# A hybrid SSM and attention layer on eight cores: rows of angles and decays spread by products with ones in place of a store and broadcast loads

**Profile.** One profiled execution on the slowest core, in us unless ns is written; L12 is line 12 of the kernel. 1 busy time (PEld: TensorE's weight loads), 2 busy tenths in 40 slices (PEclk: granted clock), 3 DMA queues, 4 the chain that ended last, 5 costly groups with the idle time before them and its releaser, 6 DMA issues. The chain is left out here.

```text
span 502.9 us, 5885 instructions; the slowest of 8 cores (489.6 to 502.9 us)
## 1 busy us (share of the span) xinstructions
PE 427.1 (85%) x2099; PEld 298.3 (59%) x2099; DVE 335.5 (67%) x533; ACT 245.9 (49%) x423; POOL 145.7 (29%) x158
## 2 busy tenths in 40 slices
PE   0999958799999899889594998999889995399994
PEld 0878846678888678668441473665476763244442
DVE  1825367878745788976837588796787652949552
ACT  3667166478765444321235434536235578387221
POOL 0005000703336232387699800091000133100000
PEclk9999979989999999999987998999899758599999
DMA  7989587786977512040292135062322338000052
GB/s 171 351 269 241 131 243 166 203 243 236 268 239 229 189 42 85 0 168 0 84 87 83 17 60 186 0 94 86 105 45 46 67 116 308 26 1 0 1 171 80
DMA packets 30868, 64.63 MB, mean 129 GB/s; under 512 B 14984, under 2 KB 16680, under 8 KB 29288
## 3 DMA queue, kind: packets, MB, share of 16 engines
q1 hardware_dynamic: 30840, 64.27, 45.6%
HBM read 58.20 MB, written 4.61 MB: 125 GB/s over the span
## 5 line engine op out<-in xcount | busy, mean ns | idle before, releaser
L850 PE MATMUL past_acc<-past_w_hi,past_x_hi 128*128 128x512 f32 x256 | 106.9, 418 | 24.5 <-DVE past_w_lo L711 12.6
L850 PE MATMUL past_acc<-past_w_lo,past_x_hi 128*128 128x512 f32 x256 | 102.5, 400 | 0.0
L850 PE MATMUL past_acc<-past_w_hi,past_x_lo 128*128 128x512 f32 x256 | 102.4, 400 | 0.0
L1193 PE MATMUL own_acc<-all_weights 128*128 128x512 f16 x312 | 76.9, 408 | 5.9 <-PEq L266 5.3
L547 DVE TENSOR_TENSOR past_x_lo<-all_weights,past_x_hi 128x1024 fp32r<-128x1024 f32 x32 | 39.9, 1248 | 51.2 <-ACT past_x_hi L419 51.1
L850 PEld LDWEIGHTS past_acc<-past_w_hi,past_x_hi 128*128 128x128 f32 x256 | 50.0, 195 | 36.4 <-DVE past_x_lo L547 14.0
L1193 PEld LDWEIGHTS own_acc<-all_weights 128*128 128x128 f16 x312 | 32.2, 106 | 46.9 <-issue 16.3
L419 ACT CAST past_x_hi<-all_weights 128x1024 fp32r<-128x1024 f32 x32 | 33.3, 1041 | 50.9 <-DMA all_weights<-in_x_t 30.1
L850 PEld LDWEIGHTS past_acc<-past_w_hi,past_x_lo 128*128 128x128 f32 x256 | 49.6, 194 | 11.0
L850 PEld LDWEIGHTS past_acc<-past_w_lo,past_x_hi 128*128 128x128 f32 x256 | 49.9, 195 | 9.8
L246 ACT ACTIVATE all_weights<-all_weights,all_gain_scaled 128x256 f16<-128x256 f32 x56 | 25.9, 501 | 46.5 <-DVE all_top L234 25.0
(11 more groups left out here) (273 smaller groups left out, 723.3 us busy)
## 6 DMA issues: line engine op xcount, KB each, us to landing
all_weights<-in_x_t SPq DMA_DIRECT2D x32, 512.0 KB, 6.9
all_weights<-in_x_tok SPq DMA_DIRECT2D x32, 512.0 KB, 5.8
all_weights<-in_w SPq DMA_DIRECT2D x7, 1024.0 KB, 7.5
all_weights<-in_w_out SPq DMA_DIRECT2D x1, 2560.0 KB, 8.9
past_u<-in_w SPq DMA_DIRECT2D x4, 512.0 KB, 10.9
past_u<-rows SPq DMA_DIRECT2D x8, 256.0 KB, 9.1
own_cos<-in_x_tok SPq DMA_DIRECT2D x4, 512.0 KB, 7.5
out<-own_sin SPq DMA_DIRECT2D x8, 256.0 KB, 2.1
```

Source lines behind the costliest of these rows:

```text
L850: last = nc.tensor.matmul(acc[:, t % 3, :], x[:, t % 3, k, :], w[:, k, :], start=m == 0, stop=m == len(steps) - 1)
L1193: last = nc.tensor.matmul(out, w[:, k, c0:c0 + P], x[:, k, :], start=m == 0, stop=m == last_step)
```

**Starting point.**

- device time, median of 3 runs: 503.01 us (502.37 to 503.12)
- the profiled execution, span of the slowest core: 502.9 us
- spans of the eight cores: 489.6 to 502.9 us
- TensorE busy (matmul): 427.1 us, 85%
- VectorE busy: 335.5 us, 67%
- ScalarE busy: 245.9 us, 49%
- GpSimd busy: 145.7 us, 29%
- moved by DMA: 64.63 MB, mean 129 GB/s

**Task.**

```python
# z = rmsnorm(x) @ w_in, split into u (512), gates, q, k, v
dt = exp(log_dt)[:, None]                       # 32 groups
mag = exp(lam_re * dt)                          # lambda: 32 groups x 64 states
ab_re, ab_im = mag * cos(lam_im * dt), mag * sin(lam_im * dt)
# bb: the discretised input matrix; ug: u as (position, 32 groups, 16 channels)
bu = einsum('blgh,gph->blgp', ug, bb)
s = associative_scan(s[t] = ab * s[t-1] + bu[t])   # complex, over 4096 positions
y = Re(C s) + D u;  y = gelu(y);  y = y * sigmoid(y @ glu_w + glu_b)
# attention with window 128, sinks and relative bias on q, k, v
h = x + concat(y * silu(g_ssm), attn * silu(g_attn)) @ w_out
out = rmsnorm(h)
```

**Change tried.** The store and the nine broadcast loads are gone. GpSimd now multiplies the rows (32 partitions, one for each group) by parts of the identity, which gives 512 columns in which each partition holds only its own row, at its own place: four such arrays for the decays, then two (high and low) for each of four pieces of angles. TensorE multiplies each by a 32x128 block of ones, in plain float32, which leaves the rows on all 128 partitions of a PSUM bank. VectorE and ScalarE read the angles and decays from PSUM. The decays use the same four banks as two pieces of angles, so the first angles wait until ScalarE has read the decays (`decay_read`). The work on the table moves: the angles go from tiles 5, 7, 9, 11 to 6, 8, 10, 12 on VectorE, and ScalarE's sines from even to odd tiles.

```diff
--- before.py
+++ after.py
@@ -293,8 +292,8 @@
                 return free[:, taken[0] - n:taken[0]]
 
             PIECE = 8 * 2 * STATE
-            theta = [scratch(PIECE).rearrange("p (v g n) -> p v g n", v=2, n=STATE) for _ in range(2)]
-            decay_rows = u[:, 12:16, :].rearrange("p t c -> p (t c)")
+            wide = [scratch(PIECE)[0:GROUPS].rearrange("p (v g n) -> p v g n", v=2, n=STATE) for _ in range(2)]
+            wide_decay = u[0:GROUPS, 12:16, :].rearrange("p t (g n) -> p t g n", n=STATE)
@@ -309,22 +308,24 @@
             turn_ps = self.ps(ctx, "turn_ps", [P, 4, P])
             v_ps = self.ps(ctx, "v_ps", [P, 2, 512])
             t_ps = self.ps(ctx, "t_ps", [P, 512])
+            by_state = lambda x: x.rearrange("p (g n) -> p g n", n=STATE)
+            decay_ps = [by_state(x) for x in (v_ps[:, 0, :], v_ps[:, 1, :], r_ps[:, :], t_ps[:, :])]
+            theta_ps = [decay_ps[0:2], decay_ps[2:4]]
...
             adding_sem = self.sem(ctx, "adding")
-            theta_loaded = [self.sem(ctx, f"theta_loaded{n}") for n in range(2)]
@@ -384,19 +385,6 @@
                         load_x(t + 3)
                     for n in range(2) if t == 0 else squares_at(t - 2) if t >= 2 else ():
                         load_tok(n + 2)
-                    if t == 5:
-                        sp.wait_ge(rows_ready, 1)
-                        sp.dma_start(self.rows.rearrange("v g n -> g v n"), rows_sb).then_inc(rows_out, 16)
-                        sp.wait_ge(rows_out, 16)
-                        sp.dma_start(decay_rows, self.rows[2].rearrange("g n -> (g n)").partition_broadcast(P)).then_inc(
-                            decay_loaded, 16)
-                    if t in (5, 6, 9, 11):
-                        n = (5, 6, 9, 11).index(t)
-                        if n >= 2:
-                            sp.wait_ge(p_ready, n - 1)
-                        for x in range(2):
-                            sp.dma_start(theta[n % 2][:, x].rearrange("p g n -> p (g n)"), self.rows[x, 8 * n:8 * n + 8].rearrange(
-                                "g n -> (g n)").partition_broadcast(P)).then_inc(theta_loaded[n % 2], 16)
                     if t == 12:
                         self.load_piece(sp, 1)
@@ -456,9 +444,12 @@
 
                 def magnitudes():
                     act.wait_ge(cst_loaded, 16)
-                    act.wait_ge(decay_loaded, 16)
-                    nc.scalar.activation(powers[:, :, 0, :], decay_rows.rearrange("p (g n) -> p g n", n=STATE), ACT.Exp,
-                                         scale=self.cst[:, TAU:TAU + 1])
+                    act.wait_ge(rows_spread, 1)
+                    for n in range(4):
+                        nc.scalar.activation(powers[:, 8 * n:8 * n + 8, 0, :], decay_ps[n], ACT.Exp,
+                                             scale=self.cst[:, TAU:TAU + 1]).then_inc(decay_read, 1)
+
+                def tile_magnitudes():
                     act.wait_ge(e_wound, 1)
                     nc.scalar.activation(mag_e, mag_e, ACT.Exp, scale=float(P))
@@ -501,11 +492,13 @@
                     move_u(t)
                     if t == 1:
                         trig_base()
+                    if t == 5:
+                        magnitudes()
                     if t == 6:
-                        magnitudes()
-                    if not odd and 3 <= b < 7:
+                        tile_magnitudes()
+                    if odd and 3 <= b < 7:
                         trig_p(b - 3)
-                    if t == 13:
+                    if t == 14:
                         trig_e()
                     if t in (16, 17):
...
                 def power_angles(n):
 
-                    v.wait_ge(theta_loaded[n % 2], 32 * (n // 2 + 1))
-                    th, tau = theta[n % 2], self.cst[:, TAU:TAU + 1]
-                    ts(ang_p, th[:, 0], tau, None, MUL, ALU.bypass)
-                    wound(ang_p, whole_p, lambda: stt(ang_p, th[:, 1], tau, ang_p, MUL, ADD))
...
                 def powers_of(n):
 
                     gs = slice(8 * n, 8 * n + 8)
                     v.wait_ge(p_trig, n + 1)
+                    v.wait_ge(decay_read, 4)
...
-                    if odd and 3 <= b < 7:
-                        powers_of(b - 3)
-                    if odd and 2 <= b < 6:
+                    if not odd and 4 <= b < 8:
+                        powers_of(b - 4)
+                    if not odd and 3 <= b < 7:
                         v.wait_ge(cst_loaded, 16)
-                        power_angles(b - 2)
+                        power_angles(b - 3)
@@ -755,14 +749,13 @@
                     if t == 3:
                         rows_out_of_psum()
                         step_powers()
-                    if t == 6:
+                    if t == 5:
                         more_powers()
-                    if t == 8:
+                    if t == 7:
                         signs()
-                    if t == 12:
-                        v.wait_ge(rows_out, 16)
+                    if t == 13:
                         tile_angles()
-                    if t == 14:
+                    if t == 15:
                         tile_powers()
@@ -790,6 +783,19 @@
                     nc.gpsimd.tensor_tensor(mag_e, over_m(s("decay")), ms, MUL)
                     nc.gpsimd.tensor_tensor(ang_e, over_m(s(f"hi{P}")), ms, MUL).then_inc(e_wound, 1)
 
+                def widen(to, n, x):
+
+                    shape = [GROUPS, 8, STATE]
+                    nc.gpsimd.tensor_tensor(to, rows_sb[:, x, :].unsqueeze(1).to_broadcast(shape),
+                                            self.ident[0:GROUPS, 8 * n:8 * n + 8].unsqueeze(2).to_broadcast(shape), MUL).then_inc(
+                                                rows_wide, 1)
+
+                def widen_angles(n):
+                    if n >= 2:
+                        g.wait_ge(rows_spread, n)
+                    for x in range(2):
+                        widen(wide[n % 2][:, x], n, x)
@@ -822,8 +828,15 @@
                     b, odd = t // 2, t % 2 == 1
                     for n in means_at(t):
                         power(n)
+                    if t == 3:
+                        g.wait_ge(rows_ready, 1)
+                        for n in range(4):
+                            widen(wide_decay[:, n], n, 2)
+                        widen_angles(0)
                     if t == 4:
                         tile_factors()
+                    if t in (5, 8, 10):
+                        widen_angles((5, 8, 10).index(t) + 1)
                     if t == 8:
                         discrete_b()
...
+                def spread_rows(to, rows):
+                    return nc.tensor.matmul(to, self.cst[0:GROUPS, ONES:ONES + P], rows, start=True, stop=True)
...
+                    if t == 4:
+                        pe.wait_ge(rows_wide, 4)
+                        for n in range(4):
+                            last = spread_rows(decay_ps[n], wide_decay[:, n])
+                        last.then_inc(rows_spread, 1)
+                    if t in (5, 7, 9, 11):
+                        n = (t - 5) // 2
+                        pe.wait_ge(rows_wide, 6 + 2 * n)
+                        pe.wait_ge(decay_read, 4)
+                        if n >= 2:
+                            pe.wait_ge(p_angle, n - 1)
+                        for x in range(2):
+                            last = spread_rows(theta_ps[n % 2][x], wide[n % 2][:, x])
+                        last.then_inc(rows_spread, 1)
```

More of the change, by code:

```diff
@@ L120, in __init__ @@
         dram = lambda name, shape: nc.dram_tensor(name, shape, F32).ap()
-        self.rows = dram("rows", [3, GROUPS, STATE])
         self.lines = dram("lines", [HEADS, CHUNK, LINE])
@@ L316, in past @@
             cst_loaded, par_loaded, bc_loaded, dve = self.sem(ctx, "cst_loaded", "par_loaded", "bc_loaded", "dve")
-            squared, decay_loaded, rstd_ready, diag_ready, r_done, xs_ready, hi_ready, lo_ready = self.sem(
-                ctx, "squared", "decay_loaded", "rstd_ready", "diag_ready", "r_done", "xs_ready", "hi_ready", "lo_ready")
+            squared, decay_read, rstd_ready, diag_ready, r_done, xs_ready, hi_ready, lo_ready = self.sem(
+                ctx, "squared", "decay_read", "rstd_ready", "diag_ready", "r_done", "xs_ready", "hi_ready", "lo_ready")
             own_hi_ready, own_lo_ready = self.sem(
@@ L322, in past @@
                 ctx, "tile_done", "u_moved", "u_turned", "u_staged", "v_done", "v_used", "pooled_sums")
-            dt_ready, decay_ready, mag_ready, ang_ready, trig_ready, theta_ready, theta_turned, rows_ready, rows_out = self.sem(
+            dt_ready, decay_ready, mag_ready, ang_ready, trig_ready, theta_ready, theta_turned, rows_ready, rows_wide, rows_spread = self.sem(
                 ctx, "dt_ready", "decay_ready", "mag_ready", "ang_ready", "trig_ready", "theta_ready", "theta_turned",
-                "rows_ready", "rows_out")
+                "rows_ready", "rows_wide", "rows_spread")
```

(9 more changed lines are left out.)

**Predicted.** TensorE was taken as the bound where the change acts, except where VectorE's low part is late. Costs of 26 us against 15 us gained gave 11 us slower, less 2 us slack: 512 us, range 505 to 519.

**Outcome.** New time over old: 1.035, so slower.

The kernel after takes 521.1 us against 503.06 us, a ratio of 1.035 (95% interval 1.029 to 1.041): slower by some 18 us, outside the forecast range.

The account below looks back on a forecast made before the run.

Parts of the forecast that it names:

- The gain from the loads: TensorE's four waits for VectorE's late low parts, 11.7 us, and half clock behind them, 3 us, go: about 15 us back.
- The two new waits: TensorE waits 7 us behind tile 4 for GpSimd's widened decays and 5 us behind tile 5 for ScalarE reading the decays.
- The products and the clock behind the waits: On TensorE, twelve products of ones at 0.87 us add 10.4 us; half clock after both new waits adds 3.7 us.
- The slack: On other cores and later in the stage, slack takes 2 us off the 11 us loss.
- The strongest way to the other side: TensorE would stand at both places anyway for late x, so only the products are paid: about 499 us.

**Why the prediction was right in direction and too small in size.**

The direction was right. The forecast was 512 us, 505 to 519; it was 521.1 us. The main cause of the loss is where the products of ones stand in TensorE's program: behind tiles 4 and 5 it must wait, 7.7 and 5.6 us on core 5, and the clock then stays at its lower level through the products and into the tiles. With the same products placed two tiles later, and the table work behind them one tile later, the kernel took 1.0075 times the time of before in place of 1.035, and its past stage ended 13.5 us earlier (the start of the stage's last products with high parts, mean of the eight cores: 255.3 us to 241.8; 239.1 in the kernel before).

Point by point, on core 5, the slowest core with the change. In the kernel before this core had these waits between 20 and 130 us (total, times, longest) and, behind the longest, this stretch (length, busy time by engine, granted clock, DMA share, GB/s):

```profile
PE past_acc L850 <- DVE past_x_lo L547: 13.0, 4, 7.9
71.00:77.00 6.00, 6.00 (x14) 4.74 (x15) 4.34 (x19) 5.95 (x7) 0.00 (x0) 0.50 0.84 278
```

- **The gain from the loads** was put at 15 us: waits of 11.7 us for late low parts and 3 us of half clock behind them, as on the slowest core of before. On core 5 they were 13.0 us and some 6 us (12 us at 0.50), and all of it went. With the loads alone left out of the kernel before, the stage ended 11.7 us earlier (mean of the cores), with 2.8 us of such waits left; that these are hidden in the changed kernel because TensorE stands elsewhere is argued, not shown. The term was about right in the mean of the cores and 4 us too small on core 5.
- **The two new waits** were put at 7 us (for the decays that GpSimd widens, since the rows leave PSUM only at 45.4 us and four products of 1.09 us follow) and 5 us (for ScalarE's cast, move, table load and reading). They were 7.7 and 5.6 us. Over the eight cores the first was 5.0 to 7.7 us, 6.1 in the mean, and the second 5.6 us on each. Right.
- **The products and the clock behind the waits** were put at 10.4 us, twelve products of 0.87 us, and 3.7 us for two stretches of half clock. This is the step that failed: what half clock costs. The products took 7.1 + 3.7 + 3 x 1.9 = 16.5 us on every core, 6.1 us over the forecast; 5.3 us of this is the half clock of the first six products, and the rest is that a pair (the high and the low part of one piece of angles) took 1.9 us rather than 1.74 even at full clock. The tiles behind the two groups ran another 8 us at half clock, a loss of 4 us. Half clock cost 9.3 us, not 3.7. The forecast took the clock to come back 3.7 us after work resumed, from a stretch behind a wait for a tile in the kernel before (there it came back only after 4.2 us, and on core 5 after 6), and took that work to be tile work. It was products of 32 rows, and those did not bring the clock back: on the eight cores it rose 10.5 to 12.3 us after the first product behind the first wait, and 7.5 to 8.5 us behind the second. With 128 rows in the same products it rose after 3.3 to 6.1 us and 4.0 to 5.4 us, and the stage ended 6.6 us earlier.
- **The slack** of 2 us that was taken off for other cores and later stages was not there: the stage ended 16.2 us later in the mean of all cores, and the kernel 18 us later.

Together on core 5: 13.3 + 16.5 + 4.0 - 13.0 - 6.0 = 14.8 us, against 17.0 measured at the end of the stage (0.4 of it a later start). Some 2 us are not placed; about 1 us of it is the change between products of 32 rows and tiles of 128, which no term counts: with two tiles a pair took 13.02 us at full clock, so 2.1 us for itself and not 1.9.

The Trainium skill, "TensorE: Matmul & The Clock Gate", section "What's actually happening", says that the default state is throttled and that activity releases the throttle. The traces agree for tiles and for products of 128 rows (0.50 to 1.00 within the four products of the first group, on all eight cores), and show that products of 32 rows, 7.1 us of them with TensorE busy all the while (7.03 of 7.10 us), did not release it.

The strongest way to the other side was that TensorE would have stood in those places for late x anyway. With the products moved back it passed both places without a wait, on all eight cores, so that was not so.

One cost lay hidden under the waits and was in no term: a series of VectorE's small steps that took 6.8 us before took 14.1 us beside GpSimd's widening. That the widening slows them rests on these times; no run separates the two. With the two long waits moved away TensorE waited 1.6 to 3.3 us for the low part behind this series. Even with the products in better places the change gave no gain: the stage ended 2.7 us later than in the kernel before, as the time of the products, 5.2 us of waits in the mean and the half clock behind the first of them use up the 11.7 us that the loads had cost.

**What to carry to other kernels.**

Work that was moved here from a DMA queue onto the bounding engine was paid for there, and also by where it stood: find out when its operand is ready, and put the product behind the first tile that ends later than that. Price the instructions that follow a wait at the lower clock until a trace shows that this kind of instruction brings it back. And look at what else shares an engine with the preparation of the operands: beside 12 us of GpSimd work a chain of small VectorE steps took twice its time.

**What the runs showed of the hardware that was not expected.**

After a wait of 7.7 us, 7.1 us of float32 products with 32 rows left TensorE at 0.50; four microseconds of a tile of 128 rows followed before it rose. The same products with 128 rows took the same 1.78 us each at half clock, but the clock rose among them, on all eight cores. At full clock a pair of these products between two tiles cost 2.1 us with 32 rows and 1.8 us with 128.

The clock also fell behind short waits. With the products two tiles later it fell behind waits of 1.6 to 3.3 us that came directly after the first group, on all eight cores with 32 rows, and behind waits of 1.9 to 4.7 us on seven of eight with 128. A group of products ahead is not needed: between two tiles, waits of 2.0 us (kernel before, core 0) and 1.85 us (loads left out, core 1) were followed by 3.4 us at 0.50, while waits of up to 1.7 us left it up, and one of 3.5 us did too (kernel before, core 4). What decides in between these is not shown.
